# Spreading the S5 pairs and conv tiles evenly through VectorE's mixer loop

### What is the reference?

```python
proj = h @ p['w_in'][l]
u, qkv, z, a_lg, b_lg, gate_a, gate_b = jnp.split(proj, split_at, axis=-1)
y_s5, s5r, s5i = s5_ssm(u, ...)              # s_t = a * s_(t-1) + b u_t (complex), y = Re(c s) + d u
...
def causal_conv(x, buf, w):                   # depthwise, 4 taps, on q, k, v
    xp = jnp.concatenate([buf.astype(x.dtype), x], axis=1)
    out = xp[:, 0:L] * w[0]
    for j in range(1, GDN_CONV):
        out = out + xp[:, j:j + L] * w[j]
    return jax.nn.silu(out), xp[:, -(GDN_CONV - 1):]
...
x = x + gt_m * out                            # after the gated DeltaNet and the output projection
f = swiglu(h, ...) if l % 2 == 0 else moe(h, ...)
x = x + gt_f * f
```

### Which lines change?

VectorE's program alone is changed, and in it the order of the same calls. Before, two pairs stand together ahead of three conv tiles, four times, and the sample part of the convolution comes at the last step. After, one pair stands at each of the steps 0, 1, 4, 5, 8, 9, 12 and 13, one conv tile follows at each of the steps 0 to 11, and the sample part comes at step 12, between the last two pairs. TensorE's, ScalarE's and GpSimd's orders stay.

```diff
                 for j in range(S5_STEPS):
-                    if j % 4 == 0:
-                        for b in range(2):
-                            s5_pair(l, j // 2 + b)
+                    if j % 4 < 2:
+                        s5_pair(l, 2 * (j // 4) + j % 4)
                     if j == 1:
                         s5_step_out(l)
-                    if j % 4:
-                        conv_tile(l, 3 * (j // 4) + j % 4 - 1)
-                    if j == S5_STEPS - 1:
+                    if j < QT:
+                        conv_tile(l, j)
+                    elif j == QT:
                         conv_samples(l)
                     if j == S5_STEPS // 2:
                         gdn_columns(l)
```

### What did one profiled run look like?

One profiled execution on the slowest core, in us unless ns is written; L12 is line 12 of the kernel. 1 busy time (PEld: TensorE's weight loads), 2 busy tenths in 40 slices (PEclk: granted clock), 3 DMA queues, 4 the chain that ended last, 5 costly groups with the idle time before them and its releaser, 6 DMA issues.

```text
span 2068.4 us, 30147 instructions
## 1 busy us (share of the span) xinstructions
PE 1987.5 (96%) x11386; PEld 1660.9 (80%) x11386; DVE 1512.7 (73%) x2180; ACT 1068.0 (52%) x1300; POOL 151.1 (7%) x240
## 2 busy tenths in 40 slices
PE   7999999799998999999799999999999999999996
PEld 3778888799997778888688778887888878788784
DVE  6795324555574885234799998999989999898986
ACT  2213210445432223111487776777767777787773
POOL 3540010000004430010000000000000000000000
PEclk9899999899999999999799999999999999999998
DMA  8485334555543454425299999999999999899992
GB/s 341 170 289 214 119 131 153 173 182 178 181 152 102 164 198 165 153 87 181 89 350 369 338 353 328 348 369 344 353 319 356 371 342 347 315 363 372 337 343 95
DMA packets 142618, 523.91 MB, mean 253 GB/s; under 512 B 16144, under 2 KB 16656, under 8 KB 141712
## 3 DMA queue, kind: packets, MB, share of 16 engines
q1 hardware_dynamic: 140112, 508.82, 68.8%
q10 hardware_dynamic: 1728, 7.90, 1.1%
q0 software_dynamic: 640, 5.35, 0.7%
HBM read 515.57 MB, written 6.43 MB: 252 GB/s over the span
## 4 chain that ended last, share of the span: by engine, by line
PE 88%; DVE 8%; ACT 3%; issue 1%; DMA 1%; ACTq 0%; DVEq 0%
PE bank L905 26%; PE bank L274 20%; PE bank L931 15%; PE bank L771 11%; PE bank L435 4%; DVE wlo L2109 3%; PE bank L451 2%; PE bank L852 1%; ACT whi L1209 1%; PE bank L892 1%; PE bank L400 1%; PE bank L385 1%; PE bank L599 1%; PE bank L730 1%; PE bank L862 1%
## 5 line engine op out<-in xcount | busy, mean ns | idle before, releaser
L2109 DVE TENSOR_TENSOR wlo<-ring,whi 128x1024 fp32r<-128x1024 f32 x756 | 910.1, 1222 | 165.0 <-ACT whi L1209 159.2
L1209 ACT ACTIVATE whi<-ring 128x1024 fp32r<-128x1024 f32 x756 | 799.3, 1059 | 315.7 <-PE bank L905 150.9
L274 PE MATMUL bank<-hT,ring 128*128 128x264 f32 x1408 | 332.5, 395 | 8.2 <-ACT hT L1055 5.1
L274 PEld LDWEIGHTS bank<-hT,ring 128*128 128x128 f32 x1408 | 270.8, 195 | 61.4 <-issue 14.9
L905 PE MATMUL bank<-whi,gh 128*128 128x512 f32 x896 | 285.8, 400 | 3.1 <-DVE wlo L2109 2.3
L905 PE MATMUL bank<-whi,gl 128*128 128x512 f32 x896 | 279.6, 393 | 0.0
L905 PE MATMUL bank<-wlo,gh 128*128 128x512 f32 x896 | 278.7, 392 | 0.0
L905 PEld LDWEIGHTS bank<-wlo,gh 128*128 128x128 f32 x896 | 168.2, 188 | 39.1
L905 PEld LDWEIGHTS bank<-whi,gl 128*128 128x128 f32 x896 | 168.0, 188 | 37.9
L905 PEld LDWEIGHTS bank<-whi,gh 128*128 128x128 f32 x896 | 161.1, 188 | 36.9 <-DVE wlo L2109 5.6
L931 PE MATMUL bank<-whi,eh 128*128 128x512 f32 x448 | 142.3, 399 | 3.2 <-DVE wlo L2109 3.2
(11 more groups left out here) (382 smaller groups left out, 2384.1 us busy)
## 6 DMA issues: line engine op xcount, KB each, us to landing
ring<-in_w SPq DMA_DIRECT2D x964, 512.0 KB, 5.2
out_gdns<-arena POOLq DMA_DIRECT2D x2, 2048.0 KB, 7.8
arena<-in_gdn ACTq DMA_DIRECT2D x2, 1536.0 KB, 6.6
xT<-in_x ACTq DMA_DIRECT2D x1, 1056.0 KB, 9.6
out_y<-hT SPq DMA_DIRECT2D x1, 1056.0 KB, 3.9
arena<-in_gdn ACTq DMA_DIRECT2D x2, 512.0 KB, 4.1
masks<-in_masks ACTq DMA_DIRECT2D x1, 512.0 KB, 11.7
cpk<-in_cpk SPq DMA_DIRECT2D x1, 512.0 KB, 5.7
```

The costliest lines, as they stand in the source:

```text
L274: ins = pe.matmul(out, w, rhs, start=start, stop=stop)
L1209: act.activation(whi[:, m % SPL, :], ring[:, r, :], ACT.Copy).then_inc(sem("hi_done"), 1)
L2109: v.tensor_tensor(wlo[:, m % SPL, :], ring[:, (low.base + m) % RING, :], whi[:, m % SPL, :].bitcast(F32), ALU.subtract).then_inc(sem("lo_d ...
```

### What were the times without the change?

| | |
|---|---|
| time, median of 3 runs | 2062.15 us (2061.37 to 2070.16) |
| the profiled execution's own time | 2070.16 us |
| its span | 2068.4 us |
| TensorE busy (PE) | 1987.5 us, 96% |
| VectorE busy (DVE) | 1512.7 us, 73% |
| ScalarE busy (ACT) | 1068.0 us, 52% |
| chain that ended last | PE 88%, DVE 8%, ACT 3% |
| 100 to 150 us (layer 0, in the loop): PE, DVE, POOL busy | 49.82, 48.11, 24.69 us |
| 700 to 750 us (layer 1, in the loop): PE, DVE, POOL busy | 49.73, 48.08, 23.63 us |

### What was expected?

TensorE was taken to set the end, VectorE nearly as busy. Waits of 2.5 us (layer 0) and 6.1 us (layer 1), about 8.7 us, on 2062.15 us gave about 2071 us, range 2065 to 2077.

### Did it help?

Change in run time: +0.77%.

| | median | runs | range |
|---|---|---|---|
| kernel before | 2066.06 us | 7 | 2061.37 to 2070.16 us |
| changed kernel | 2082.05 us | 7 | 2072.77 to 2086.67 us |

The changed kernel takes 1.0077 of the time of the kernel before, 95% interval 1.0059 to 1.0094: slower by about 16 us, or 0.8%. The profiled execution of the changed kernel took 2078.24 us, with a span of 2076.4 us, 8.0 us over the span of the first profile.

A forecast was written before the change was run, and what follows sets the result against it.

The forecast's parts named there:

- The kind of the cost: In both layer loops: no saving on TensorE, which never waited before; VectorE would free pair 3's bank late, making TensorE wait.
- The sum: TensorE waits at step 9, 2.5 us in layer 0 and 6.1 us in layer 1: about 8.7 us, without a clock term.
- The starting time: Time of the kernel before, taken as 2062.15 us, to which about 8.7 us was added.
- The shift of pair 3's bank: Both layers: two more conv tiles ahead of pair 3's read, 3.1 us, plus GpSimd's about 2.7 and some 0.7: 6.5 us.
- The forecast wait in layer 1: TensorE at the `bu` call of step 9, for pair 3's bank: 6.5 us later less 0.4 us slack, 6.1 us.
- Pair 5's bank: Layer 1, next such `bu` call, 20.55 us later: about level; if late by 2 us, part of the case near 2076 us.
- The slack of 4 us: Layer 0, kernel before: pair 3 read by 106.0 us, TensorE came at 110.06 us, 4.0 us of slack.
- the 2.5 us forecast for pair 3's bank: Layer 0, TensorE's wait at the `bu` call of step 9: 6.5 us later less 4.0 us slack, 2.5 us.

### Why the prediction failed

**The kind of the cost was right, its place only in part.** The prediction said that nothing is to be won on TensorE, and that VectorE would free PSUM banks too late, namely the bank of pair 3 in both layers. The kernel did become slower through late banks: with pairs 0 to 5 put back in twos, and nothing else undone, it took 1.0013 of the old time in place of 1.0077. In layer 1 pair 3's bank was the one that cost; in layer 0 it was pair 1's.

**The main cause.** Parting the pairs puts conv tiles between a pair and the one before it, so VectorE reads the banks of the odd pairs later, and TensorE, which reopens each bank seven groups on, stands still. In the profile of the changed kernel its waits are 0.75 and 4.40 us in layer 0 and 0.51 and 4.88 us in layer 1, 10.5 us together; with the slower TensorE clock behind the two long ones the loops grow by about 18.4 us. The measured median grew by 16 us.

**The step that failed: the clock was put at nothing.** The sum held waits alone, 8.7 us. Behind the waits of 4.40 and 4.88 us TensorE went on at a lower granted clock (0.67 to 0.82 and 0.73 to 0.76 over 10 us stretches, between its levels of 1.2 and 2.4 GHz): 32 products took 10.44 and 9.74 in place of 7.39 us. In all the slow stretches add 3.1 and 4.2 us, 7.3 of the 18.4 us. The old kernel with nothing but one bank freed 5.1 us later showed the same: a wait of 4.70 us, 7.87 us lost by the next S5 output, and a total slower by about 6.6 us. The Trainium skill, page "TensorE: Matmul & The Clock Gate", Part 1, says that the default state is throttled and that activity releases the throttle. In the loops the trace agrees with that rule: 1.00 granted in the kernel before, where TensorE had no break, and 0.76 in the 10 us that hold the wait of 4.88 us. Ahead of the loop the profile cannot bear it out: from 50 to 70 us TensorE counts as busy for 19.90 of 20 us in the kernel before and had 0.71 granted.

**The starting time was low as well.** The forecast of 2071 us was built on 2062.15 us, the median of the first three runs; all seven runs gave 2066.06. That is 3.9 of the 11 us between 2071 and the measured 2082.05. The other 7.3 us are growth that was not forecast: 16.0 us in place of 8.7. That the waits alone came near their sum, 10.5 us in place of 8.7, is in part luck: layer 0 had 5.15 us of them in place of 2.5, and for other banks.

**The shift of pair 3's bank was sized well.** It was forecast as 6.5 us and measured 5.8 us in both layers (from pair 0's last read to pair 3's: 29.99 in place of 24.17 us in layer 1). The forecast wait in layer 1, 6.1 us, was 4.88 with 0.51 more ahead of it. Pair 5's bank was forecast to come about level. In the changed kernel it was free 4.7 us before TensorE opened it (746.41 against 751.08 us), most of that because the slow stretch had held TensorE back. When pairs 0 to 3 were put back in twos, TensorE waited 2.42 us for it.

**TensorE's arrival in layer 0 was taken as fixed.** The slack of 4 us that the forecast gave pair 3's bank in layer 0, and its silence on the banks of pairs 0 and 1, came from one profile in which the clock was low (0.71 from 50 to 70 us) ahead of the loop, so that TensorE came to the input products that reopen pair 0's bank at 87.79 us. In a second profile of the same kernel it came at 82.70, with 0.9 us of slack for pair 3's bank, and in the changed kernel's at 79.87. Conv tile 0 took 3.3 us between pairs 0 and 1, and the bank of pair 1 became the late one: 4.40 us of wait where none was forecast, while the 2.5 us forecast for pair 3's bank there did not appear, as TensorE had already been held up.

**The waits are not a sum of single causes.** With pairs 0 and 1 alone put back together, no time was won (1.0082), and TensorE waited 5.74 us for pair 3's bank in layer 0. With pairs 2 and 3 together as well it took 1.0048, and pair 5's bank held TensorE in layer 1. VectorE, busy for some 96% of the loop, holds TensorE through whichever bank comes next. Only with pairs 0 to 5 all in twos did the time come back to within 3 us.

**GpSimd's share.** A conv tile takes 1.55 us with GpSimd quiet (4.64 us for three) and 4.24 us with GpSimd at work on the previous pair; a pair's two bank reads take 0.69 us each in both cases. The Trainium skill, page "SBUF — State Buffer", section "SBUF: two separate sides", calls the port pair that VectorE and GpSimd share an exclusive lock and not a split of bandwidth. The trace agrees: the conv tile's three instructions have two SBUF inputs, stretch to 1.62, 1.38 and 1.21 us beside GpSimd's of 1.27, 1.33 and 1.16 us, and each ends 0.3 us after GpSimd's. In the new order this stretched tile stands ahead of the next pair's bank, where before GpSimd's work on the first pair of a two fell beside the second pair's own reads, sum and scans. No run took GpSimd's work away, so its part of the 16 us is not measured.

What stays open: the profile of the kernel with pairs 2 and 3 alone put back accounts for 3.7 us in its loops, while its ratio says 10. Where the rest lies is not shown. The profile of the kernel with pairs 0 to 3 in twos leaves a part open too: of its 10 us it holds 6.5 in the second halves of its loops, and the 4.7 us of layer 0's first half came with an early arrival of TensorE (79.99 us), whose effect on the old order no profile shows.

### What carries over to other kernels?

When two engines are both busy and share buffers in rotation, an even interleave can be worse than doing first what frees a buffer; here it cost 16 us of 2066. Put the reads that release banks ahead of work that nobody waits for. Before pricing a reorder, list for every rotating buffer when it is released and when it is asked for again, all of them and not only the tightest, and do so for the earliest arrival of the waiting engine, not only for the one in the profile. Add to a TensorE wait of several us the slow products behind it; here they cost 3 to 4.5 us each time. Take the time to start from out of enough runs: the median of the first three runs here lay 3.9 us under that of all seven.

### What did the runs show of the hardware?

- In these kernels a stretch of lower granted clock followed TensorE waits of 4.40, 4.70, 4.88 and 5.74 us and cost 3.1 to 4.5 us beside the wait. Waits of 2.21 and 2.42 us were followed by one too, at 3.2 and 3.1 us.
- Short waits went both ways. After 0.85 us, and after 0.70 and 1.07 us within 4 us of each other, 32 products took 8.84 and 10.28 us in place of 7.39. After 0.51 us they took 7.39, and after 1.33 us 48 products took 10.95 in place of 10.85.
- The same kernel, run twice, had granted clocks of 0.80 and 0.90 from 30 to 80 us, and TensorE came to the loop 5.1 us apart; the two executions' times differ by 2.75 us (2070.16 and 2067.41).
